# One of the two table products of the state scan made by GpSimd, in a Hymba-style hybrid decoder layer

### What does this kernel compute?

```python
lam_bar = jnp.exp(lam * dt)
b_bar = ((lam_bar - 1.0) / lam)[..., None] * b_mat
bu = jnp.einsum('blgc,gpc->blgp', ug, b_bar)          # (b, l, G, P), complex
bu = bu.at[:, 0].add(lam_bar * x0)
def combine(e1, e2):
    a1, b1 = e1
    a2, b2 = e2
    return a1 * a2, a2 * b1 + b2
_, xs = lax.associative_scan(combine, (a, bu), axis=1)   # per-token states
y = jnp.real(jnp.einsum('gcp,blgp->blgc', c_mat, xs))
```

### Which lines change?

The product of the scanned states with the sine table, one 128x512 float multiplication for each of the 32 pairs, goes from VectorE to GpSimd, at the place in the step list where VectorE made it. It starts behind the second scan, and VectorE's combination of the two products waits for its signal. VectorE's product with the cosine table now waits for the second scan itself. The load of the next table into the buffer waits for both products. The yield of 0.72 between the two steps is left out.

```diff
@@ chain(pr) of the plan
             self.add('chain', half, pr, 4, ())
             yield 0.72
             self.add('chain', half, pr, 5, ())
-            yield 0.72
             self.add('chain', half, pr, 6, ())
             if pr + 2 < 16:
-                self.add('tab', half, pr + 2, [(S.ssm, (half, pr, 'c'))] + self.tabs_out)
+                self.add('tab', half, pr + 2, [(S.ssm, (half, pr, 'c')), (S.wq, (half, pr))] + self.tabs_out)
             yield 0.72
             self.add('chain', half, pr, 7, xb[pr % 6])
@@ vector, 'chain'
                 elif i == 5:
+                    pass
+                elif i == 6:
                     en.wait_ge(S.ssm, (half, pr, 's1'))
-                    e.tensor_tensor(out=W, in0=Q, in1=T, op=mul).then_inc(*S.ssm((half, pr, 't')))
-                elif i == 6:
                     e.tensor_tensor(out=P, in0=Q, in1=C, op=mul).then_inc(*S.ssm((half, pr, 'c')))
                 elif i == 7:
                     en.wait_ge(S.ssm, (half, pr, 'c'))
+                    en.wait_ge(S.wq, (half, pr))
                     en.after(had)
@@ gpsimd
+            elif kind == 'chain' and a[2] == 5:
+                half, pr, _, _ = a
+                T = m.tab[half][pr % 2][:, 1, :].unsqueeze(1).to_broadcast([128, 2, HN])
+                en.wait_ge(S.dma('tab%d%d' % (half, pr % 2)), pr)
+                en.wait_ge(S.ssm, (half, pr, 's1'))
+                if pr > 0:
+                    en.wait_ge(S.ssm, (half, pr - 1, 'l'))
+                e.tensor_tensor(out=m.Tb[half], in0=m.Qb[half], in1=T, op=ALU.mult).then_inc(*S.wq((half, pr)))
```

More of the change, by code:

```diff
@@ L58 @@
               'proj', 'uev', 'qev', 'kev', 'vproj', 'vev', 'kvo', 'score', 'pexp', 'pv', 'den', 'lnd', 'rden', 'attn',
-              'z', 'ssm', 'xz', 'y', 'gsq', 'gpoly', 'gtanh', 'gel', 'turned',
+              'z', 'ssm', 'wq', 'xz', 'y', 'gsq', 'gpoly', 'gtanh', 'gel', 'turned',
               'sz', 'sxb', 'supd', 'sst', 'sy', 'sgsq', 'sgpoly', 'sgtanh', 'sgel', 'sput',
@@ L69, in __init__ @@
          self.down, self.res, self.proj, self.uev, self.qev, self.kev, self.vproj, self.vev, self.kvo, self.score,
-         self.pexp, self.pv, self.den, self.lnd, self.rden, self.attn, self.z, self.ssm, self.xz, self.y, self.gsq,
+         self.pexp, self.pv, self.den, self.lnd, self.rden, self.attn, self.z, self.ssm, self.wq, self.xz, self.y, self.gsq,
          self.gpoly, self.gtanh, self.gel, self.turned, self.sz, self.sxb, self.supd, self.sst, self.sy, self.sgsq,
```

### What does the profiler show before the change?

One profiled execution on the slowest core, in us unless ns is written; L12 is line 12 of the kernel. 1 busy time (PEld: TensorE's weight loads), 2 busy tenths in 40 slices (PEclk: granted clock), 3 DMA queues, 4 the chain that ended last, 5 costly groups with the idle time before them and its releaser, 6 DMA issues.

```text
span 1286.5 us, 21394 instructions; the slowest of 8 cores (1279.8 to 1286.5 us)
## 1 busy us (share of the span) xinstructions
PE 1218.0 (95%) x7486; PEld 658.2 (51%) x7486; DVE 667.1 (52%) x1351; ACT 394.2 (31%) x686; POOL 128.0 (10%) x210
## 2 busy tenths in 40 slices
PE   5999999999999999999999699999999898999998
PEld 1443444445664466655556343344445555666666
DVE  3467755462586368743541486578624551222226
ACT  3435211642224422233442124431234441101123
POOL 2112110120000000011200000000111000110000
PEclk9999999999999999999999899999999998999999
DMA  8669664485543244354472543444364177573423
GB/s 190 150 123 229 143 134 72 74 104 85 109 92 71 34 89 93 70 79 66 66 122 39 109 95 70 66 88 87 64 101 80 25 178 134 84 123 70 68 33 140
DMA packets 74311, 123.76 MB, mean 96 GB/s; under 512 B 27288, under 2 KB 42040, under 8 KB 73792
## 3 DMA queue, kind: packets, MB, share of 16 engines
q0 software_dynamic: 43632, 80.79, 40.3%
q1 hardware_dynamic: 30576, 41.61, 11.0%
HBM read 186.60 MB, written 18.58 MB: 159 GB/s over the span
## 4 chain that ended last, share of the span: by engine, by line
PE 76%; DVE 9%; DMA 6%; issue 4%; ACT 4%; SPq 1%; DVEq 0%; ACTq 0%; POOLq 0%; POOL 0%
PE ps L1154 40%; PE ps L1166 21%; PE ps L1178 2%; DMA wf<-wgu 2%; PE ps L1361 2%; PE psy L1361 2%; PE psy L1178 2%; DMA wf<-wd 2%; DVE hA_s L1592 1%; DMA xT_s<-xT 1%; DVE hB_s L1592 1%; PE psy L1219 1%; PE ps L1201 1%; PE psy L1136 1%; PE psy L1256 1%
## 5 line engine op out<-in xcount | busy, mean ns | idle before, releaser
L1154 PE MATMUL ps<-hB_s,wf 128*128 128x384 bf16 (+1 forms) x2112 | 332.3, 319 | 8.1 <-DMA wf<-wgu 4.7
L1154 PE MATMUL ps<-hA_s,wf 128*128 128x512 bf16 x1376 | 307.6, 384 | 4.0 <-DVE hA_s L1592 2.8
L1166 PE MATMUL ps<-aT_s,wf 128*128 128x512 bf16 (+4 forms) x1628 | 302.8, 342 | 3.9 <-DMA wf<-wd 2.1
L1601 DVE TENSOR_TENSOR aT_s<-ps,sg_s 128x512 bf16<-128x512 f32 (+2 forms) x220 | 130.3, 595 | 289.7 <-PE ps L1154 251.7
L1154 PEld LDWEIGHTS ps<-hB_s,wf 128*128 128x128 bf16 x2112 | 207.3, 98 | 129.6 <-issue 13.6
L1416 ACT ACTIVATE sg_s<-ps 128x512 f32<-128x512 f32 (+2 forms) x220 | 114.0, 522 | 466.6 <-PE ps L1154 460.8
L1166 PEld LDWEIGHTS ps<-aT_s,wf 128*128 128x128 bf16 x1628 | 154.5, 98 | 142.8 <-issue 17.8
L1154 PEld LDWEIGHTS ps<-hA_s,wf 128*128 128x128 bf16 x1376 | 135.3, 99 | 168.0 <-issue 15.1
L1609 DVE SCALAR_TENSOR_TENSOR xT_s<-ps,xT_s 128x512 f32<-128x512 f32 (+4 forms) x168 | 96.0, 574 | 172.5 <-PE ps L1166 172.2
L2067 POOL DMA_DIRECT2D wf<-wgu x87 | 46.7, 537 | 673.2 <-PE ps L1154 525.6
L2067 POOL DMA_DIRECT2D wf<-wd x59 | 32.2, 546 | 369.1 <-PE ps L1166 198.5
(11 more groups left out here) (247 smaller groups left out, 981.3 us busy)
## 6 DMA issues: line engine op xcount, KB each, us to landing
wf<-wgu POOLq DMA_DIRECT2D x87, 512.0 KB, 5.3
wf<-wd POOLq DMA_DIRECT2D x59, 352.0 KB, 4.5
scr_tab<-hB_s SPq DMA_DIRECT2D x8, 512.0 KB, 6.9
hA_s<-scr_tab SPq DMA_DIRECT2D x16, 256.0 KB, 3.3
hB_s<-scr_tab SPq DMA_DIRECT2D x16, 256.0 KB, 3.2
yT<-xT_s SPq DMA_DIRECT2D x8, 512.0 KB, 6.6
xT_s<-xT SPq DMA_DIRECT2D x4, 768.0 KB, 8.8
wm_s<-wout POOLq DMA_DIRECT2D x12, 256.0 KB, 4.0
```

Of the source, the lines that this page charges most:

```text
L1154: mm = e.matmul(ps[b][:, :n], w4[:, u, kc, :], m.hs(kc, ti), start=kc == 0, stop=kc == KC - 1)
L1166: mm = e.matmul(ps[b][:, :n], w3[:, jj, :], m.as_(jj, ti)[:, o:o + n], start=jj == 0, stop=jj == NJH - 1)
L1601: e.tensor_tensor(out=m.as_(jj, ti), in0=ps[UP_BANK[s]][:, :n], in1=m.sg[s % 2][:, :n], op=mul).then_inc(*S.prod(key))
```

### How long did it take before?

| what | us |
|---|---|
| time, median of 3 (1288.47 to 1386.6) | 1290.52 |
| profiled execution | 1288.14 |
| its span, the slowest core (others from 1279.8) | 1286.5 |
| TensorE busy in the span | 1218.0 (95%) |
| VectorE busy | 667.1 (52%) |
| ScalarE busy | 394.2 (31%) |
| GpSimd busy | 128.0 (10%) |

### What happened to the run time?

Run time went up by 1.8%.

| | before | after |
|---|---|---|
| time, median of 4 | 1289.49 us (1288.35 to 1386.6) | 1313.43 us (1311.66 to 1314.33) |
| profiled execution | 1288.14 us | 1314.33 us |
| VectorE busy | 667.1 us (52%) | 658.5 us (50%) |
| GpSimd busy | 128.0 us (10%) | 178.4 us (14%) |

After over before is 1.0178, 95% interval 1.0161 to 1.0196: 24 us slower, under the 2% line but far out of the noise.

A forecast was written before the change was run, and what follows sets the result against it. TensorE was taken to bound the chain stretches, VectorE close behind. VectorE's lag of 5 to 22 us, of which buffers and the down stage absorb perhaps 8, left 5 us more: 1295 us, range 1282 to 1312.

The forecast's parts named there:

- TensorE bounds the stretches, VectorE is close behind: While the state chains run, 335 to 400 us: TensorE busy 63.76 of 65 us, VectorE 56.00 us.
- the 10 us that the prediction set as a bound: TensorE's waits at the Bu product, 3.5 and 6.2 us: a lighter VectorE can return some 10 us at most.
- One after the other: 0.4 us a pair longer: Behind the scan, products taking turns: VectorE goes on after 1.74 us instead of 1.37 us, before the handshake.
- its guess for the handshake: Some 0.15 us a pair for the signal between GpSimd and VectorE, unless a feed-forward product fills the gap.
- The estimate of 1.05 us for GpSimd: Length of GpSimd's float sine product, taken from its only multiply of this shape, on int32, 1.052 us.
- The denser plan puts VectorE behind: Gate and up stages: VectorE falls behind by 0.2 to 0.9 us a pair, 5 to 22 us over some 24 pairs.
- the looser down stage: Down stage of the feed-forward, taken as loose: with buffers it absorbs perhaps 8 us of VectorE's lag.
- Feed-forward work hides the wait: 1282 us: Strongest opposing case: both products run at once, most of the 10 us at the Bu product returns; no chance of its own.

### Why was the prediction right on the direction and wrong on the size?

**Main cause.** The denser pacing of the plan cost most of the time, and not GpSimd's product. Each half's state chains run beside three stages of the feed-forward (gate and up, down, gate and up); these six stages took 584.6 us before and 606.6 us after, 22.0 of the 24 us. Each pair of state blocks was paced 0.72 cheaper, as if VectorE's time for the sine product had come free. With that one yield taken out and both products left on VectorE the six stages took 15.8 us more than before; with GpSimd's product and the yield kept, 2.2 us more. GpSimd's product thus costs 2.2 us where VectorE has slack and 6.2 us (606.6 against 600.4) where it has none. The product did not come free: about 22 us of sine products left VectorE, but beside GpSimd its 32 cosine products grew from 22 to 32 us, and its busy time fell by about 9 us. Nor would a free product have paid for the denser list: with the sine product left out of both, the denser list took 11.1 us more than the old one.

**"TensorE bounds the stretches, VectorE is close behind": right.** With the sine product left out at the old pacing only 4.6 us came back, within the 10 us that the prediction set as a bound on what a lighter VectorE can return.

**"One after the other: 0.4 us a pair longer": right on the mechanism.** The prediction left open whether VectorE's cosine product and GpSimd's sine product would run side by side or one after the other. They nearly take turns: alone 0.69 us on VectorE and 1.26 us on GpSimd, together 1.81 us. So the way from the scan to the combination of the two products grew from 1.50 to 2.03 us where no feed-forward product lay between, within the 0.4 to 0.55 us that the prediction gave for this case with its guess for the handshake. Feed-forward products on VectorE filled part of the gap, as it allowed: over all pairs the median grew by 0.16 us, from 1.97 to 2.13 us. The estimate of 1.05 us for GpSimd, taken from its int32 multiplication, was short by 0.2 us. The Trainium skill, "SBUF — State Buffer", section "Who interferes with whom", says that a VectorE instruction with two SBUF inputs contends with a GpSimd instruction that reads SBUF and not with one that only writes it. The runs agree on both: the cosine product takes up to 1.80 us beside the multiplication, and at most 0.69 us in every pair when GpSimd fills a buffer for 0.95 us in place of the multiplication.

**"The denser plan puts VectorE behind": right in sign, and the main term, but mis-sized.** The prediction let about 0.9 us of spacing go in each pair while VectorE's time hardly shrinks, so that VectorE falls behind by 0.2 to 0.9 us a pair, 5 to 22 us over 24 pairs in the gate and up stages. (In the trace before, the scans of 28 pairs run in them, which would have made it 6 to 25 us.) It let buffers and the looser down stage absorb 8 us, and ended at 5 us. 22.0 us were measured. That this equals the upper end of its 5 to 22 us is luck, for 6.2 us of it are GpSimd's product and a part comes from moved work that the prediction did not count. Two steps failed:

- The lag was not absorbed. TensorE goes through its list in order, so a Bu product (the matmuls that feed the chain of the next pair) whose PSUM bank VectorE has not yet read holds up the feed-forward's matmuls behind it. In the six stages TensorE's waits grew from 29.7 to 47.2 us. On core 6 the waits for the chain at the Bu product grew by 6.2 us (from 3.5 and 6.2 to 6.0 and 9.9 us), those at the first attention scores of the two halves by 5.8 us, and the feed-forward's matmuls waited another 2.8 us for VectorE's product of gate and up. One wait at a Bu product is now 5.95 us long, where the longest before was 3.5 us, and the granted clock of the ten microseconds around it is 0.70. In the rows of core 6, busy time and TensorE's timeline:

```profile
880.00:890.00 10.00, 4.05 (x14) 1.62 (x13) 9.22 (x18) 0.00 (x0) 1.92 (x2) 0.70 0.38 75
```

```profile
886.57 1.01 PE L1235 MATMUL ps<-ux_s,BzR_s 128*128 128x256 bf16 x4 [5.95 <-DVE hB_s L1667]
```

TensorE was busy 4.05 of those ten microseconds, and it ran at 1.2 instead of 2.4 GHz for a part of them and of what followed: the four matmuls of that Bu product took 1.01 us, those of the Bu product before it 0.60 us. Over the six stages core 6 was granted 1.2 GHz for 13.6 us before and for 27.2 us after. The prediction had no term for that; all the matmul time that the six stages gained is 4.5 us of the 22.0.

- The down stage was not loose. The denser list moves work into it: in half 0 the second scan of three pairs instead of one falls there, VectorE is busy 43.47 us instead of 29.93 us, and the stage grew from 69.0 to 76.3 us; the gate and up stage behind it gave back only 2.8 us. With no sine product at all in the denser plan it still took 75.7 us, so this growth does not hang on who makes the product. The rows of this stage on core 6, before, after, and with the yield taken out alone (length, then TensorE, its weight load, VectorE, ScalarE, GpSimd, granted clock):

```profile
391.66:460.61 68.95, 63.42 (x390) 32.17 (x388) 29.93 (x58) 27.65 (x47) 4.23 (x8) 1.00 0.32 55
```

```profile
395.55:472.90 77.35, 67.77 (x427) 34.43 (x430) 43.47 (x80) 29.71 (x49) 9.94 (x12) 0.96 0.28 52
```

```profile
389.21:464.54 75.33, 65.25 (x428) 33.89 (x430) 43.60 (x84) 29.73 (x49) 4.25 (x8) 1.00 0.32 58
```

TensorE's busy time in the stage grew by 4.35 us after the change. 37 matmuls more, which came from the next stage, make some 1.8 us of it, for with the yield taken out alone and the clock at 1.00 it grew from 63.42 to 65.25 us; the rest goes with the lower clock. Waits make the other 4 us; among them are now 3.1 us in front of the second attention score and 1.6 us in front of the states' product with C.

That wait shows what moved. The states of every four pairs go through a product with C and a GELU, whose steps run on TensorE, ScalarE and VectorE. In all three kernels with the old pacing the second GELU of half 0 started about 10 us after the next gate and up stage had begun (at 470.5 us before); in all four with the denser list it started 5 to 6 us after the down stage had begun, right ahead of the exponential of the first attention score. ScalarE goes through its list in order, so the exponential, and with it TensorE's second score, which needs the same PSUM banks, came behind both GELU steps and the load of a table. With the denser list and no sine product at all, ScalarE's timeline shows it (L1458 and L1461 are the GELU, L1444 the exponential):

```profile
396.87 1.02 ACT L1458 ACTIVATE rt_s<-psy 128x1024 f32<-128x1024 f32 x1 [4.95 <-PE psy L1255]
399.31 1.06 ACT L1461 ACTIVATE rt_s<-rt_s 128x1024 f32<-128x1024 f32 x1 [1.42 <-DVE rt_s L1717]
400.38 1.28 ACT L1444 ACT_TABLE_LOAD   x1
401.67 1.08 ACT L1444 ACTIVATE sg_s<-ps 128x512 bf16<-128x512 f32 x2
```

So pricing the denser plan by VectorE's time a pair alone was too little: where the product is left out and VectorE loses its 0.69 us along with the spacing, the prediction's own lower bound of 0.2 us a pair makes 5 us, and 11.1 us were measured.

**"Feed-forward work hides the wait: 1282 us": ruled out.** Even without any sine product the best launch took 1294.63 us at the denser pacing and 1285.25 us at the old one.

The 11.1 us that the denser list costs without any product are 8.0 us of TensorE's waits and 3.1 us of matmul time. How these waits divide between VectorE's lag and the moved steps stays open, and so does how much of the multiplication's cost is its length and how much the collision; no run took these apart.

### What carries over to other kernels?

One of two products moved to another engine shortens the chain only if both are done sooner there, collisions included: here two products of 0.69 us on VectorE stood against 1.81 us on the two engines. Where a plan paces side work by estimated costs, moving a step and re-pacing it are two changes; put the pacing down only by what the trace shows to be freed, and time it alone. Look also at which steps a denser list moves into another stage and in front of what: here a GELU came to stand ahead of the exponential of the first attention score, in every kernel with the denser list. And where the bound engine runs its list in order, do not count on a lag of its partner being absorbed: ask what the rest of the list waits for behind the first late product.

### What did the runs show of the hardware that was not expected?

- A float multiplication of 128x512 took GpSimd 1.25 to 1.28 us where VectorE's product did not delay it, the int32 one of the same shape 1.05 us in the median.
- VectorE's and GpSimd's two products, where they overlapped, took 1.80 to 1.83 us together, a little less than the sum of 0.69 and 1.26 us, in whichever order they began.
